# A DeepNorm encoder with two mixture-of-experts layers: normalizations that finish and turn x in halves, the low part of x on GpSimd, another order in routing, and a sixth expert with a fixed place, loaded ahead of the sort

## The diff under test

1. `finish` writes the normalized x in two halves; in the first three normalizations a half is four of every eight columns, those that one half of `turn_x` reads, so that turning, copying and the router's matmuls (or the first projection's) wait for halves. The last one is in halves of 512 columns, and each is stored by itself.
2. The low part of x is computed on GpSimd; the high part of the second tile comes on ScalarE after the router's sigmoid.
3. The matmuls of the shared expert are moved: six of eight steps of its first tile run before the positions, and all eight of the second tile after the second group's gate-and-up. VectorE's product for the shared expert comes after `perm`.
4. Expert 5 has the place 9, that of the extra buffer, whatever its load, so one half of its weights is issued before the normalization ends. The second turn also issues the load of place 14 (the first place of the third turn) into the buffer that the extra one leaves free, and the third turn leaves that load out.
5. The matmuls that only keep TensorE's clock up are fewer: 14 become 11 after the first layer, and groups of 4 between `turn_x` and its use are gone.

```diff
@@ -33,7 +33,8 @@
 FIXED = 4
-KNOWN = FIXED + 1
+KNOWN_PLACES = list(range(FIXED + 1)) + [2 * FIXED + 1]
+KNOWN = len(KNOWN_PLACES)
 TURN = 5
...
@@ -52,7 +53,7 @@
 CAPACITY = [SLOTS] * FIXED + [SLOTS, LIGHT, LIGHT, SLOTS, SLOTS] * TURNS
-BY_LOAD = sorted(range(NE), key=lambda place: (-CAPACITY[place], place))
+BY_LOAD = KNOWN_PLACES + sorted(set(range(NE)) - set(KNOWN_PLACES), key=lambda place: (-CAPACITY[place], place))
 LAMBDA_INIT = 0.8 - 0.6 * math.exp(-0.3 * 0)
...
@@ -397,18 +398,16 @@
+            def load_extra(layer, half):
+
+                cols = slice(half * GU // 2, (half + 1) * GU // 2)
+                sp.dma_start(extra[half], expert_gu(layer, FIXED + 1)[:, cols]).then_inc(extra_in, 16)
+
             def load_first_turn(layer):
...
                 e = [FIXED] + [expert_at(FIXED + i) for i in range(1, TURN)]
-                ahead = expert_at(FIXED + TURN)
-
-                def load_extra(half):
-                    cols = slice(half * GU // 2, (half + 1) * GU // 2)
-                    sp.dma_start(extra[half], expert_gu(layer, ahead)[:, cols]).then_inc(extra_in, 16)
-
-                load_extra(1)
...
@@ -430,7 +429,7 @@
                 piece(0, 0, 1)
-                load_extra(0)
+                load_extra(layer, 0)
                 sp.wait_ge(dn_ps, 2 * g - 2)
...
@@ -438,14 +437,15 @@
-            def load_group(layer, it, u):
+            def load_group(layer, it, u, loaded=()):
...
                 for s in slots:
-                    sp.dma_start(gate_up_of(s), expert_gu(layer, e[s])).then_inc(gu_in[s], 16)
+                    if s not in loaded:
+                        sp.dma_start(gate_up_of(s), expert_gu(layer, e[s])).then_inc(gu_in[s], 16)
                 sp.wait_ge(dn_ps, g * 2 - 2)
...
@@ -467,6 +467,8 @@
                     load_gate_halves(layer, g, slots[1:] if u == 0 else slots, e, 3 * layer + 2 + u)
+                    if u == 0:
+                        sp.dma_start(gate_up_of(0), expert_gu(layer, expert_at(2 * TURN + FIXED))).then_inc(gu_in[0], 16)
                     sp.wait_ge(dn_ps, g * 2 - 2)
...
@@ -535,15 +537,18 @@
                 load_item(k)
+                load_extra(layer, 1)
                 k += 1
-                sp.wait_ge(x_ready, 4 * layer + 2)
+                sp.wait_ge(x_ready, 8 * layer + 4)
                 load_fixed(layer, 1, (), (1,))
-                sp.wait_ge(xT_ps, 2 * (2 * layer + 2))
+                sp.wait_ge(xT_ps, 4 * (2 * layer + 2))
                 sp.wait_ge(x_split, TT * (layer + 1))
...
                 load_second_turn(layer)
-                with sp.Fori(2, TURNS - 1) as it:
+                load_group(layer, 2, 0, loaded=(0,))
+                load_group(layer, 2, 1)
+                with sp.Fori(3, TURNS - 1) as it:
                     for u in range(2):
...
@@ -565,9 +570,11 @@
             for tt in range(TT):
-                sp.wait_ge(x_ready, 4 * (DEPTH - 1) + 3 + tt)
-                sp.dma_start(out[0, tt * P:(tt + 1) * P, :], x[:, tt, :]).then_inc(out_stored, 16)
-            sp.wait_ge(out_stored, 16 * TT)
+                for half in range(HALVES):
+                    cols = slice(half * BANK, (half + 1) * BANK)
+                    sp.wait_ge(x_ready, 4 * (2 * DEPTH - 1) + 2 * tt + half + 1)
+                    sp.dma_start(out[0, tt * P:(tt + 1) * P, cols], x[:, tt, cols]).then_inc(out_stored, 16)
+            sp.wait_ge(out_stored, 16 * TT * HALVES)
...
@@ -582,22 +589,26 @@
                     pe.wait_ge(x_loaded[tt], 16)
-                else:
-                    pe.wait_ge(x_ready, 2 * (b - 1) + tt + 1)
-                for j in range(J):
-                    t = pe.transpose(ps[:, 2 * tt + j // 4, (j % 4) * P:(j % 4 + 1) * P],
-                                     x[:, tt, j:D:J], ident)
-                t.then_inc(xT_ps, 1)
+                for half in range(HALVES):
+                    if b:
+                        pe.wait_ge(x_ready, 4 * (b - 1) + 2 * tt + half + 1)
+                    for j in range(4):
+                        t = pe.transpose(ps[:, 2 * tt + half, j * P:(j + 1) * P],
+                                         x[:, tt, 4 * half + j:D:J], ident)
+                    t.then_inc(xT_ps, 1)
...
-            def xT_wait(b, tt):
-                pe.wait_ge(xT_act, 2 * b + tt + 1)
-                if b == 0 or tt == 1:
+            def xT_wait(b, tt, half):
+                if half and (b == 0 or tt == 1):
                     pe.wait_ge(xT_dve, b + tt + 1)
+                elif b == 0:
+                    pe.wait_ge(xT_act, tt + 1)
+                else:
+                    pe.wait_ge(xT_act, 3 * b + (half if tt == 0 else 2))
...
@@ -881,12 +894,9 @@
                     turn_x(2 * layer + 1, tt)
-                    if tt == 0:
-                        keep_warm(4)
-                    else:
-                        shared_gate_up(0, range(1, 2))
-                    xT_wait(2 * layer + 1, tt)
                     for j in range(J):
+                        if j % 4 == 0:
+                            xT_wait(2 * layer + 1, tt, j // 4)
                         t = pe.matmul(ps[:, 4, tt * NE:(tt + 1) * NE], xT[:, j, tt * P:(tt + 1) * P], w_router[:, j, :],
...
@@ -1000,7 +1010,7 @@
                     turn_hidden(g, 0)
-                    shared_gate_up(1, range(2, J))
+                    shared_gate_up(1, range(J))
                     down(g, 0, 0, (1, 2), downs)
...
@@ -1108,10 +1118,9 @@
-                shared_gate_up(0, range(2, J))
-                shared_gate_up(1, range(0, 1))
+                shared_gate_up(0, range(1, J - 1))
                 positions()
-                shared_gate_up(1, range(1, 2))
+                shared_gate_up(0, range(J - 1, J))
                 pe.wait_ge(x_split, TT * (layer + 1))
...
@@ -1135,12 +1144,12 @@
-            keep_warm(14)
+            keep_warm(11)
             for tt in range(TT):
                 turn_x(2, tt)
-                keep_warm(4)
-                xT_wait(2, tt)
-                rows_unit(item("in", 1, 0).rearrange("p (j n) -> p j n", j=J), tt, 12 + tt)
+                for half in range(HALVES):
+                    xT_wait(2, tt, half)
+                    rows_unit(item("in", 1, 0).rearrange("p (j n) -> p j n", j=J), tt, 12 + tt, range(4 * half, 4 * half + 4))
             n = 14
...
@@ -1239,10 +1248,10 @@
-                act.wait_ge(xT_ps, 2 * b + tt + 1)
-                n = 1 if b == 0 or tt == 1 else 2
-                f(xT[:, 0:4 * n, tt * P:(tt + 1) * P].rearrange("p (a j) t -> p a j t", a=n),
-                  ps[:, 2 * tt:2 * tt + n, :].rearrange("p a (j t) -> p a j t", j=4)).then_inc(xT_act, 1)
+                for half in range(1 if b == 0 or tt == 1 else HALVES):
+                    act.wait_ge(xT_ps, 4 * b + 2 * tt + half + 1)
+                    f(xT[:, 4 * half:4 * half + 4, tt * P:(tt + 1) * P],
+                      ps[:, 2 * tt + half, :].rearrange("p (j t) -> p j t", j=4)).then_inc(xT_act, 1)
...
@@ -1250,17 +1259,17 @@
-            def split_x(tt):
-
+            def split_x(n, tt):
+
+                act.wait_ge(x_ready, 4 * n + 2 * tt + 2)
                 f(x_hi[:, tt, :, :], x[:, tt, :].rearrange("t (p j) -> t j p", j=J)).then_inc(xhi_ok, 1)
...
                     f(rstd[:, tt:tt + 1], eps_var[:, tt:tt + 1], ACT.Sqrt).then_inc(ln_std, 1)
-                    if n % 2 == 0:
-                        act.wait_ge(x_ready, 2 * n + tt + 1)
-                        split_x(tt)
+                    if n % 2 == 0 and tt == 0:
+                        split_x(n, 0)
                     if n < 3:
...
@@ -1359,6 +1368,7 @@
                 f(score, ps[:, 4, 0:P].rearrange("p (a e) -> p a e", a=TT), ACT.Sigmoid).then_inc(score_ok, 1)
+                split_x(2 * layer, 1)
                 base = layer * GROUPS
...
@@ -1569,6 +1579,15 @@
+        @block.gpsimd
+        def _(pool):
+            for layer in range(DEPTH):
+                for tt in range(TT):
+                    pool.wait_ge(xhi_ok, TT * layer + tt + 1)
+                    nc.gpsimd.tensor_tensor(x_lo[:, tt, :, :], x[:, tt, :].rearrange("t (p j) -> t j p", j=J),
+                                            x_hi[:, tt, :, :].bitcast(F32), ALU.subtract).then_inc(x_split, 1)
+
+
         @block.vector
...
@@ -1612,15 +1631,23 @@
                     link(nc.vector.reciprocal(rstd[:, tt:tt + 1], rstd[:, tt:tt + 1]))
-                    stt(out=x[:, tt, :], in0=x[:, tt, :], scalar=rstd[:, tt:tt + 1], in1=w[:, D:2 * D],
-                        op0=ALU.mult, op1=ALU.add).then_inc(x_ready, 1)
+                    bias = w[:, D:2 * D]
+                    for half in range(HALVES):
+                        if n == 3:
+                            v, b = (t[:, half * BANK:(half + 1) * BANK] for t in (x[:, tt, :], bias))
+                        else:
+                            v, b = (t.rearrange("p (d j) -> p d j", j=J)[:, :, 4 * half:4 * half + 4] for t in (x[:, tt, :], bias))
```

(25 more changed lines are left out.)

## What the kernel has to compute

```python
x = layer_norm(ALPHA * x + mixer(x), ln_gain[layer, 0], ln_bias[layer, 0])
h = moe(x, moe_router[layer], moe_router_bias[layer], moe_w_gate_up[layer], moe_w_down[layer],
        shared_w_gate_up[layer], shared_w_down[layer])
x = layer_norm(ALPHA * x + h, ln_gain[layer, 1], ln_bias[layer, 1])

def moe(x, ...):                  # 64 experts of 1024 x 512 and 256 x 1024, and a shared one
    scores = sigmoid(x @ w_router)            # 4 of 8 groups are kept, then the best 8 experts of each token
    idx, w = top_k(masked(scores + bias), 8)
    w = w / sum(w) * 2.5
    y = sum over the chosen experts e of w_e * swiglu(x, w_gate_up[e], w_down[e])
    return y + swiglu(x, ws_gate_up, ws_down)
```

## The kernel as it stood

| | before |
|---|---|
| median of 3 runs | 1302.02 us (1298.76 to 1304.57) |
| profiled execution, its time | 1303.77 us |
| profiled execution, its span | 1302.0 us |
| granted TensorE clock, mean | 0.983 |
| PE busy | 1223.4 us (94%) |
| ACT busy | 342.3 us (26%) |
| DVE busy | 290.1 us (22%) |
| POOL busy | 0.2 us |
| HBM traffic | 455.15 MB, mean 350 GB/s |

### One profiled run, no edit

The page is one execution under the profiler, slowest core; times in us unless marked ns, Lnnn a source line. Parts: engine busy times, 40 slices in busy tenths (PEclk is TensorE's granted clock), DMA queues, the critical chain, the costliest instruction groups (busy, mean ns, idle before and its releaser), DMA issues.

```text
span 1302.0 us, 19274 instructions
## 1 busy us (share of the span) xinstructions
PE 1223.4 (94%) x7421; PEld 618.3 (47%) x7422; DVE 290.1 (22%) x671; ACT 342.3 (26%) x881; POOL 0.2 (0%) x4
## 2 busy tenths in 40 slices
PE   9998999999999888889999999999999998888996
PEld 4444554444444444344468555544444443344442
DVE  1233541101111111110305833511111111111013
ACT  1234323212222222222114531332222222222212
POOL 0000000000000000000000000000000000000000
PEclk9999999999999999999999999999999999999988
DMA  8363669999999999999863337699999999999995
GB/s 292 130 270 117 234 270 419 415 413 420 425 424 424 427 427 423 425 424 421 345 220 131 131 109 279 255 420 408 424 411 424 423 427 425 426 425 424 427 418 232
DMA packets 66212, 455.15 MB, mean 350 GB/s; under 512 B 5984, under 2 KB 6384, under 8 KB 30832
## 3 DMA queue, kind: packets, MB, share of 16 engines
q1 hardware_dynamic: 66160, 454.41, 85.3%
HBM read 453.34 MB, written 1.05 MB: 349 GB/s over the span
## 4 chain that ended last, share of the span: by engine, by line
PE 71%; DMA 23%; DVE 2%; ACT 2%; issue 1%; SPq 0%; DVEq 0%
PE ps L815 23%; DMA odd<-in_moe_w_gate_up 21%; PE ps L608 9%; PE ps L854 9%; PE ps L786 5%; PE ps L865 5%; PE ps L619 4%; PE ps L635 4%; PE ps L876 2%; DMA stream<-in_hgrn_w_in 1%; PE ps L965 1%; PE ps L830 1%; PE ps L954 1%; PE ps L837 1%; ACT work L1238 1%
## 5 line engine op out<-in xcount | busy, mean ns | idle before, releaser
L1238 ACT ACTIVATE work<-ps 128x512 f32<-128x512 f32 (+3 forms) x254 | 120.3, 476 | 598.0 <-PE ps L815 415.7
L815 PE MATMUL ps<-odd,work 128*64 128x512 f32 x832 | 198.5, 632 | 29.9 <-DMA odd<-in_moe_w_gate_up 29.9
L815 PE MATMUL ps<-stream,work 128*32 128x512 f32 x736 | 162.5, 593 | 12.2 <-DMA w_gu<-in_moe_w_gate_up 10.2
L815 PE MATMUL ps<-w_gu,work 128*32 128x512 f32 x768 | 169.5, 594 | 0.0
L608 PE MATMUL ps<-stream,xT 128*128 128x512 f32 x320 | 142.9, 597 | 1.0 <-DMA stream<-in_attn_w_in 0.8
L1903 DVE TENSOR_TENSOR y_lo<-ps,y_hi 128x512 fp32r<-128x512 f32 x104 | 71.9, 691 | 302.1 <-ACT y_hi L1238 302.1
L815 PEld LDWEIGHTS ps<-odd,work 128*64 128x64 f32 x832 | 65.5, 145 | 149.5 <-issue 149.5
L1898 DVE SCALAR_TENSOR_TENSOR work<-work,small,ps 128x256 f32<-128x256 f32 x52 | 25.0, 481 | 470.2 <-ACT work L1238 455.6
L786 PE MATMUL ps<-pick,x_hi 128*128 128x256 f32 x416 | 114.2, 307 | 0.0
L786 PEld LDWEIGHTS ps<-pick,x_hi 128*128 128x128 f32 x416 | 78.8, 190 | 58.9 <-issue 58.9
L786 PE MATMUL ps<-pick,x_lo 128*128 128x256 f32 x416 | 103.4, 282 | 0.0
(11 more groups left out here) (225 smaller groups left out, 1071.9 us busy)
## 6 DMA issues: line engine op xcount, KB each, us to landing
w_gu<-in_moe_w_gate_up SPq DMA_DIRECT2D x40, 2048.0 KB, 21.1
odd<-in_moe_w_gate_up SPq DMA_DIRECT2D x40, 2048.0 KB, 23.0
w_dn<-in_moe_w_down SPq DMA_DIRECT2D x52, 1024.0 KB, 22.8
odd<-in_moe_w_down SPq DMA_DIRECT2D x48, 1024.0 KB, 20.5
stream<-in_moe_w_gate_up SPq DMA_DIRECT2D x20, 2048.0 KB, 14.5
stream<-in_moe_w_down SPq DMA_DIRECT2D x24, 1024.0 KB, 20.8
odd<-in_moe_w_gate_up SPq DMA_DIRECT2D x24, 1024.0 KB, 13.3
w_gu<-in_moe_w_gate_up SPq DMA_DIRECT2D x16, 1024.0 KB, 15.4
```

The source lines that it names most:

```text
L815: t = pe.matmul(ps[a:b, bank, :], xg[:, u, j, a:b], gate_block(s, j), start=(j == 0), stop=(j == J - 1))
L1238: return nc.scalar.activation(out_, in_, func, **kw)
```

## Timing with the edit

Change in run time: +0.74%.

The changed kernel took 1312.26 us (median of 6 runs, 1310.06 to 1313.84), the kernel before 1303.57 us (median of 6, 1298.76 to 1304.57). The ratio is 1.0074 with a 95% interval of 1.0061 to 1.0088: slower by 0.7%, some 9 us. The profiled execution took 1312.3 us, with a span of 1310.5 us and a mean granted clock of 0.978.

The account below looks back on a forecast made before the run. The DMA rate was taken to bound the experts' stages, with the third turn's loads waiting for TensorE. TensorE's 0.9 us per layer (1.8 us) and the store's 0.5 us made 2.3 of 1302 us: 1299.5 us, 8 in 10 between 1294.0 and 1303.0.

Parts of the forecast that it names:

- GpSimd's part ends before the gather and costs nothing: Routing, x_lo's subtraction on GpSimd: claimed to end before the gather, at no cost.
- a slower end would need GpSimd to hold VectorE or the gather up by some 4 us for each layer: The way to a slower kernel: GpSimd holding up VectorE or the gather some 4 us per layer; slower given 0.04.
- halves bring the logits forward by 2.0 us: Routing, second tile: with x in halves its logits end at 161.2 us, not 163.2 us, 2.0 us less.
- positions 2.6 us earlier: Routing: positions start behind 12 shared matmuls, not 14, at 166.5 us for 169.1 us, 2.6 us less.
- four more shared matmuls take 1.7 us back: Shared expert's second tile: 16 matmuls where 12 ran, four more of 0.44 us, leaving TensorE only 0.9 us ahead.
- loading ahead gives nothing: Expert loads: 1 MB early, worth 2.5 us, only widens the third turn's gap, where the queue waits for TensorE.
- the second normalization of layer 0 gives nothing: Layer 0's second normalization: followed by a wait for loads, so it gives nothing.
- the last store 0.5 us less: Kernel's end: the last store is half the size, some 0.5 us less of 4.1 us.

## Afterwards

### Why the prediction was wrong

The forecast was 1299.5 us, between 1294.0 and 1303.0 us, and no change of note; measured were 1312.26 us, 0.7% slower. The forecast's own sum of 2.3 us, taken from 1302.02 us, gives 1299.7 us.

**The main cause.** GpSimd's 2.85 us subtraction of x_lo ran while VectorE picked the experts, and a VectorE compare of two SBUF operands took 2.23 us in place of 0.17 us, up to the end of the GpSimd instruction. TensorE, with nothing left to do, waited 1.63 us, and behind that wait its granted clock was 0.51, the 1.2 GHz level, for about 7 us of gather and sort; in layer 1 the gather's matmuls ran at the same slow pace (0.41 us for 0.28 us) for about 4 us. With the GpSimd work cut into eight instructions, nothing else changed, the kernel took 1304.2 us for 1312.3 us: the compare 0.38 us, the wait 0.27 us, the clock 1.0. The Trainium skill, SBUF — State Buffer, section "Who interferes with whom", states that a VectorE instruction with two SBUF inputs and a GpSimd instruction that reads SBUF exclude each other and that the second to come blocks until the first is done; this case's trace agrees: the compare ended 0.03 us behind the end of the GpSimd instruction.

**Step: "GpSimd's part ends before the gather and costs nothing".** This step failed. It does end before the gather (167.70 us, the gather starts at 172.8 us), which was the wrong thing to ask. What counted was which VectorE operations fall in those 2.85 us, and those were on the chain from the logits to the positions, the matmuls that count the experts' loads. The compare lost 2.1 us in each of the two layers. In layer 0 the first tile's subtraction also stretched a normalization step of the second tile from 1.28 to 2.17 us.

**Step: a slower end would need GpSimd to hold VectorE or the gather up by some 4 us for each layer.** This was thought unlikely, 0.04. The size was right, some 8 us for two layers, and the mechanism was half seen. By the traces, against the kernel with GpSimd in pieces, the hold put the positions 1.4 us later in each layer, and the clock behind it added 3.2 us from the positions to the sort in layer 0 and 1.6 us in layer 1: 7.6 us of the 8.0 us between the two kernels. With eight matmuls of no use to fill TensorE's wait, and VectorE as late as ever, the kernel took 1306.0 us, 6.3 us less (good to 0.7 us). So the clock was the larger part. The Trainium skill, TensorE: Matmul & The Clock Gate, section "What's actually happening", says that the throttled clock is the default and that recent activity lifts it; the trace agrees in that the clock of 1.0 held with the wait filled and fell to 0.51 with it open.

In the second mixer's first 256 matmuls the changed kernel lost 1.5 us more (58.5 us for 57.0 us), behind a wait of 5.2 us for a load (2.8 us before). Whether this belongs to the change is open. The clock was low at the start of that stage in the kernel before as well (0.57 over 4 us). The 256 matmuls took 57.2 us behind waits of 4.0 us (GpSimd in pieces) and 2.6 us (TensorE's wait filled), and 58.4 us behind 5.4 us (x_lo on VectorE). But they also took 58.2 us behind 4.9 us in the other kernel with GpSimd in pieces, the one with the shared matmuls in their old order. The two short ones are their kernels' fastest executions and the last two are their kernels' slowest, so the difference may be one between executions.

**Step: halves bring the logits forward by 2.0 us.** The size was right in layer 1, and the cause was another. From the output projection to the start of the second tile's logits it is 26.1 us for 27.9 us, 1.8 us less. But with the halves kept and x_hi put back ahead of xT's copy on ScalarE (x_lo on VectorE) it is 28.0 us: the copy had waited for x_hi, and it was x_hi's move behind the sigmoid that let the logits come earlier. Whether that move would do so without the halves was not tried. In layer 0 the gain was 0.7 us, and 0.9 us with GpSimd in pieces, where no normalization step is stretched. What stood in the way there seems to be TensorE's wait for the shared expert's weights, which ended at 158.3 us both before and after.

**Step: positions 2.6 us earlier.** This failed as a consequence: in layer 0 they came 0.2 us later, and in layer 1, counted from the output projection, 0.8 us earlier. With GpSimd in pieces they come at 167.8 us for 169.1 us in layer 0, 1.3 us earlier, and 2.2 us earlier in layer 1. So the term was about twice too large in layer 0 and nearly right in layer 1, once the hold is gone.

**Step: four more shared matmuls take 1.7 us back.** The traces bear this out: from the positions to the 64 matmuls that lead up to the third turn it is 119.9 us for 114.9 us in layer 0, of which 3.3 us lie before the sort (the clock) and 1.7 us behind it. With GpSimd in pieces and the shared matmuls in their old order, the stretch behind the sort is back at the 110.2 us of the kernel before, for 111.9 us with the pieces alone. But 16 shared matmuls and not 12 then ran ahead of the positions, and the kernel took 1303.6 us, which can't be told from the 1304.2 us of GpSimd in pieces alone.

**Step: loading ahead gives nothing.** Right. The kernel before with the fixed expert and the loads ahead alone took 1302.6 us, ratio 0.9995 (0.9982 to 1.0007). The loads of the third turn's group are released by TensorE, and the 1 MB that was won before the sort was lost at that gap: 6.94 MB for 7.98 MB in the 20 us around it, and 382 for 383 GB/s over the whole stretch from 165 to 310 us.

**Step: the second normalization of layer 0 gives nothing.** Right: from the last scatter to the second mixer's 256 matmuls, which wait for a load, it is 27.6 us for 27.4 us.

**Step: the last store 0.5 us less.** Right. From the start of the last tile's final normalization step to the end of the span it is 3.9 us for 4.4 us.

The terms by the two traces: layer 0 to the third turn +5.3 us (logits -0.7, to the positions +1.0, clock +3.3, matmuls +1.7); its end +4.8; second mixer +1.5, whose cause is open; layer 1 to the third turn +2.6 (logits -1.8, positions +1.0, clock +1.7, matmuls +1.7); the end -0.5. With 0.1 us for the start of the mixer that is 8.5 us.

### What to carry to other kernels

Before work goes to GpSimd, list the VectorE operations that will run beside it and look for those with two operands in SBUF: here one of 0.17 us was held for 2.06 us, the whole rest of the GpSimd instruction. Where the overlap can't be avoided, cut the GpSimd instruction; eight pieces cost it 1.1 us more and gave the kernel some 8 us back.

When work is moved out of a place where TensorE would wait, ask what the clock does after that wait: here 1.6 us open cost 3.3 us of gather and sort in layer 0 and 1.7 us in layer 1, and eight matmuls of no use in the gap gave 6.3 us back.

When something comes earlier after a change of several parts, ask the trace which wait went away: here it was that of the copy behind x_hi on ScalarE, and the halves without that move gave nothing.

Loads issued ahead of time counted here only up to the next load that another engine releases, the third turn's.

### What the runs showed of the hardware that was not expected

A wait of TensorE of 1.63 us was followed by a granted clock of 0.51 over 5 us. Waits of 1.1 to 1.2 us for the shared expert's weights left it at 1.0 in four kernels, and so did one of 1.36 us between two groups of the experts' matmuls. In the kernel with the shared matmuls in their old order one of 1.33 us did not: the clock was 0.64 from 157 to 160 us, and eight turning matmuls took 1.91 us for 1.05 us. In the kernel with x_lo on VectorE a wait of 1.86 us in layer 1 was followed by 0.69 over 5 us. So the length of a wait did not tell by itself what the clock did behind it.

GpSimd's subtraction of 128x1024 took 2.85 us where VectorE took 2.02 to 2.10 us; in eight pieces it took 3.8 to 4.0 us, and 5.8 us where VectorE's long normalization steps ran beside it, which suggests that the hold works both ways; that was not tried by itself.
